# First layer's front in token halves: the second half's front woven between the first half's expert units, its weights read a second time, the memory keys of layer 1 moved

## The chip, the cores and the metric

The kernel runs on one core of one Trainium2 chip. The metric is the device time of one execution in microseconds (us). TensorE (PE) multiplies matrices, VectorE (DVE) and ScalarE (ACT) work on tiles, GpSimd (POOL) issues the indirect gathers and SyncE (SP) issues the other transfers.

## The reference, cut to what matters

Two decoder layers are computed for 256 tokens of width 1024 with 256 memory tokens. Layer 0 mixes tokens with gated linear attention (GLA) and stick-breaking attention, layer 1 with block attention and a linear recurrence. Both then attend to the memory and end in a product-key expert layer, where each token takes 16 experts in each of 8 heads, so 128 rows of `u` and `v` per token:

```python
q = (xi @ wq).reshape(Tb, PEER_HEADS, 2, PEER_DQ // 2)
s = jnp.einsum('thcd,hcnd->thcn', q, subkeys)
s1, i1 = lax.top_k(s[:, :, 0], K)
s2, i2 = lax.top_k(s[:, :, 1], K)
...
top_s, pos = lax.top_k(cand, K)
eidx = jnp.take_along_axis(cidx, pos, axis=-1)
g = jax.nn.softmax(top_s, axis=-1)
ue = u[eidx]
ve = v[eidx]
act = jax.nn.gelu(jnp.einsum('td,thkd->thk', xi, ue), approximate=False)
return jnp.einsum('thk,thkd->td', (g * act), ve)
```

GLA and stick-breaking attention are causal, so tokens 128 to 255 need the keys, the values and the GLA sums of tokens 0 to 127, and tokens 0 to 127 need nothing of the others. Everything behind the mixer works token by token, with the memory keys and values shared.

## The kernel before, in words

The 256 tokens are two halves of 128. The experts of a layer are 256 **units**, 128 for each half (`PAIRS`), 512 in all. A unit is one expert row for each of 128 tokens: POOL gathers 128 rows of 2048 floats (1.049 MB) from HBM into one of the eight arena slots (`SLOTS`, line 2140), DVE takes the dot product of `u` with the token (line 1755), ACT makes GELU, gain and a diagonal matrix (line 1119), and PE adds diagonal times `v` into PSUM (line 574, `mm`). A gather waits until the unit eight before it has left its slot. The gathers start when routing has written indices (`idxT`, line 1725), 32 units for each `idx_ready`; the routing of a pair of heads is a round of some eighty small DVE instructions (lines 1632 to 1725).

What comes ahead of the experts in a layer (normalisation, mixer, cross-attention, queries and key scores of the experts) is here called its **front**. In layer 0 the front is done for all 256 tokens at once, before any unit: GLA in levels, with projections between the levels (`LEVEL_FILL`), then the stick-breaking heads, the output projection, cross-attention (`cross`) and the expert queries (`peer`, jobs `pq` and `ps`). Its scratch lies in the arena, the expert queries in the last slot but one to be gathered into: POOL therefore waits for job `ps0.7` before the eighth gather (line 2137). In layer 1 the front runs per half, woven between the units of the other work: engines run the front as generators, and after each unit they take one step of each (`clock`, `until(g)` yields until unit `g` is done). The front of layer 1, half `t`, begins behind unit `LATER_FROM[t]`, that is 128 and 256, and the keys and values of layer 1's memory (`memory1`) are computed from unit `MEMORY_FROM` = 54.

Weights come in blocks of 2.097 MB through a ring of four places (`RING`); SP loads them in the order of `weight_blocks`, and each load waits until the block that held the place was last used (`load`, line 526). Layer 0 loads each block once, layer 1 once for each half. A PSUM result is a numbered job in one of eight banks (`psum_jobs`); a job waits for the bank's previous user.

Of the kernel before, what the change touches and what calls it, by code (L numbers as in the profile page):

```python
# [15 lines left out]
D = 1024  # L16
T = 256
M = 256
# [52 lines left out]

RECTS = ((0, 1, 16, 0), (1, 3, 8, 16), (4, 4, 4, 40), (8, 8, 1, 56))
CANDS = 64
LATE_EXP = 64
# [3 lines left out]
MEMORY_FROM = 54  # L78
LATER_FROM = (PAIRS, 2 * PAIRS)
LATER_RING = 3  # L80
FRONT_BANKS = 4
MO_ORDER = (0, 2, 1, 3, 4, 6, 5, 7)

# [34 lines left out]
def weight_blocks(d):  # L118


    out = []

    def keys(l):
        out.append((f"xk{l}", d[f"xk{l}"], f"xk{l}.1"))

    def values(l):
        out.append((f"xv{l}", d[f"xv{l}"], f"xv{l}.1"))

    def rest(l, end, mark):
        out.append((f"xq{end}", d[f"xq{l}"], f"xq{mark}"))  # L130
        out.append((f"xo{end}", d[f"xo{l}"], f"xo{end}.{3 if l == 0 else 1}"))
        for b in range(4):
            out.append((f"pq{end}{b}", d[f"pq{l}_{b}"], f"pq{end}.{2 * b + 1 if l == 0 else b}"))
            if b == l == 0:
                out.append((f"sub{end}", d["subkeys"][l], f"ps{end}.7"))

    out.append(("ev_qk", d["ev_qk"], "gk"))
    out.append(("ev_gv", d["ev_gv"], "gv1"))
    for n in ("sq", "sk", "sv", "gr"):
        out.append((f"ev_{n}", d[f"ev_{n}"], f"{n}1"))  # L140
    keys(0)
    out += [(f"ev_out{b}", d[f"ev_out{b}"], f"ev_out{2 * b + 1}") for b in range(2)]
    values(0)
    rest(0, "0", "0.1")
    keys(1)
    values(1)
    for t in range(TT):
        for n in ("rx", "mq", "mk", "mv", "rg"):
            out.append((f"od_{n}{t}", d[f"od_{n}"], f"{n}.{t}"))
        out += [(f"od_out{t}{b}", d[f"od_out{b}"], f"od_out{t}.{b}") for b in range(2)]  # L150
        rest(1, f"1{t}", f"1{t}")
    return out


def ring_places(blocks):

    last, uses, places = {}, {}, []
    first_late = [name for name, _, _ in blocks].index("xk1")
    for b in range(len(blocks)):
        s = b % RING if b < first_late else (b - first_late) % LATER_RING  # L160
# [6 lines left out]
XA_LAG, SB_LAG, MO_LAG = 2, 2, 2  # L167
LEVEL_FILL = ["sq0", "sq1", "sk0", "sk1", "sv0", "sv1", "gr0", "gr1"]
X_ROWS = ((0, 1), (2, 3), (), ())
MEM_LEVEL = 3  # L170
KEY_STEPS = (1, 3, 5, 7)


def psum_jobs():

    jobs = []

    def attention(score, flip, mix, heads, per_mix, lag, fill):


        for h in range(heads + lag + 1):
            if h < heads:
# [2041 lines left out]
```

## Time and profile before

| what | value |
|---|---|
| time, median of 3 runs | 1772.32 us (1768.85 to 1773.32) |
| profiled execution, its time | 1770.8 us |
| profiled execution, its span | 1768.3 us |
| busy in the span: PE, DVE, ACT, POOL | 77%, 56%, 39%, 36% |
| mean granted TensorE clock | 0.829 |
| moved by DMA | 638.98 MB, 361 GB/s over the span |

The span runs from the first to the last instruction; the time of the execution holds 2.5 us more. Busy shares are averages over stages that differ: in the first 300 us hardly anything is gathered, after that the transfers run at one rate to the end. So the table says little on what a change in one stage is worth; that is read by stage, from windows of the span.

### The profile page before, as it was taken

To read this page: it belongs to the slowest core of one execution; us is meant where nothing else is said; L and a number is where in the kernel's file an instruction comes from. 1 tells how busy PE (TensorE), PEld (TensorE's weight loads), DVE (VectorE), ACT (ScalarE), POOL (GpSimd) and SP (SyncE) were. 2 spreads that over 40 slices of the span, in tenths; PEclk is the share of its full clock that TensorE was granted. 3 is DMA by queue.
4 is the path that set the end of the run, shared out by engine and by line. 5 is a ranking of instruction groups with operands and counts; after the bars stand their busy time and mean duration, and the time that the engine had idled before them with its cause. 6 is when DMAs were issued, how large, how long until landed. Compare 5 with 4: busy or idle time off the path is not lost.

```text
span 1768.3 us, 22015 instructions
## 1 busy us (share of the span) xinstructions
PE 1364.8 (77%) x7624; PEld 638.5 (36%) x7624; DVE 988.4 (56%) x2410; ACT 689.3 (39%) x1947; POOL 630.5 (36%) x516
## 2 busy tenths in 40 slices
PE   6999989756587766978789668978788576766666
PEld 4766768511121112634356113535355121111111
DVE  3344225799854445474446884574448965445443
ACT  1224241233444334464443344564533443333332
POOL 0000001135442464334243444333333456555652
PEclk9999999967787967989799667988899866666666
DMA  8231223699999999999999999999999999999996
GB/s 333 101 138 48 96 77 144 283 421 420 421 421 419 418 421 421 412 421 423 420 421 421 420 418 418 420 422 422 414 409 372 411 420 421 421 421 422 420 422 281
DMA packets 82222, 638.98 MB, mean 361 GB/s; under 512 B 9264, under 2 KB 9536, under 8 KB 10432
## 3 DMA queue, kind: packets, MB, share of 16 engines
q0 software_dynamic: 73728, 536.90, 73.5%
q1 hardware_dynamic: 8384, 100.68, 14.0%
q8 instruction: 60, 0.98, 0.2%
q14 instruction: 50, 0.41, 0.1%
HBM read 636.50 MB, written 1.05 MB: 361 GB/s over the span
## 4 chain that ended last, share of the span: by engine, by line
PE 39%; DMA 28%; DVE 15%; ACT 8%; issue 6%; POOL 3%; POOLq 0%; ACTq 0%; DVEq 0%; PEldq 0%
PE psum L574 39%; DMA arena<-in_experts,idxT 28%; DVE arena L1755 8%; POOL arena L2140 3%; ACT cst L1119 2%; ACT L1119 1%; ACT gains L1119 1%; ACT sqb L1119 1%; ACT gelus L1119 1%; DVE red L1724 1%; ACT L1124 1%; ACT ring L1119 1%; DVE hT L1839 0%; ACT arena L1119 0%; DVE cst L1716 0%
## 5 line engine op out<-in xcount | busy, mean ns | idle before, releaser
L574 PE MATMUL psum<-arena,cst 64*64 64x512 f32 (+1 forms) x4148 | 751.9, 805 | 369.6 <-ACT cst L1119 365.9
L2140 POOL DMA_INDIRECT arena<-in_experts,idxT x512 | 630.3, 1231 | 1110.4 <-PE psum L574 734.9
L1755 DVE CUSTOM_DVE_ANT_0 arena<-arena,xrow 128x1024 f32<-128x1024 f32 x512 | 619.0, 1222 | 375.0 <-DMA arena<-in_experts,idxT 372.9
L574 PEld LDWEIGHTS psum<-arena,cst 64*64 64x64 f32 (+1 forms) x4148 | 141.6, 161 | 858.8 <-ACT cst L1119 795.0
L1119 ACT ACTIVATE gelus<-red 128x1 f32<-128x1 f32 x512 | 102.9, 201 | 619.5 <-DVE red L1755 614.2
L574 PE MATMUL psum<-hT,ring 128*128 128x128 f32 (+1 forms) x1824 | 302.1, 322 | 3.1 <-DVE hT L1555 3.1
L574 PEld LDWEIGHTS psum<-hT,ring 128*128 128x128 f32 x1824 | 265.5, 196 | 86.7 <-issue 68.7
L1119 ACT ACTIVATE cst<-cst,gains 128x128 f32<-128x128 f32 x512 | 206.3, 403 | 17.1
L1119 ACT ACTIVATE gains<-gelus,gateT 128x1 f32<-128x1 f32 x512 | 150.8, 295 | 17.0
L1119 ACT ACTIVATE arena<-psum 128x512 f32<-128x512 f32 (+3 forms) x51 | 27.2, 542 | 170.8 <-PE psum L574 170.8
L574 PE MATMUL psum<-mixT,ring 128*128 128x128 f32 (+1 forms) x416 | 65.0, 311 | 0.0
L574 PEld LDWEIGHTS psum<-mixT,ring 128*128 128x128 f32 x416 | 58.0, 191 | 18.3 <-issue 15.1
L1119 ACT ACT_TABLE_LOAD x43 | 55.2, 1283 | 0.8
L574 PE MATMUL psum<-ring,hT 128*128 128x512 f32 x96 | 45.4, 619 | 0.0
L1119 ACT ACTIVATE ring<-psum 128x512 f32<-128x512 f32 x28 | 16.6, 596 | 71.4 <-PE psum L574 51.1
L1119 ACT ACTIVATE sqb<-xT 128x512 f32<-128x512 f32 x24 | 14.6, 627 | 73.7 <-DVE xT L1563 36.4
L574 PE MATMUL psum<-arena 64*128 64x128 f32 (+4 forms) x256 | 39.0, 311 | 3.9 <-DVE arena L2047 2.4
L1755 DVE DVE_READ_ACCUMULATOR2_ANT red<- 128x1 f32 x512 | 41.8, 82 | 0.0
L574 PEld LDWEIGHTS psum<-arena 64*128 64x128 f32 (+2 forms) x256 | 28.3, 181 | 14.5 <-issue 8.0
L2059 DVE COPY_PREDICATED arena<-cst,psum 128x512 f32<-128x512 int32 x16 | 11.7, 730 | 39.0 <-PE psum L574 38.7
L574 PE MATMUL psum<-sqb,cst 128*128 128x128 f32 (+1 forms) x120 | 30.6, 409 | 2.2 <-ACT sqb L1119 2.2
L1845 DVE TENSOR_TENSOR xT<-xT,psum 128x512 f32<-128x512 f32 x8 | 5.5, 687 | 37.9 <-PE psum L574 20.1
(220 smaller groups left out, 832.2 us busy)
## 6 DMA issues: line engine op xcount, KB each, us to landing
ring<-in_pq SPq DMA_DIRECT2D x12, 2048.0 KB, 7.8
arena<-in_experts,idxT POOLq DMA_INDIRECT x512
ring<-in_od_out SPq DMA_DIRECT2D x4, 2048.0 KB
ring<-in_xq SPq DMA_DIRECT2D x3, 2048.0 KB
ring<-in_xo SPq DMA_DIRECT2D x3, 2048.0 KB, 7.7
ring<-in_xk SPq DMA_DIRECT2D x2, 2048.0 KB
ring<-in_ev_out SPq DMA_DIRECT2D x2, 2048.0 KB, 7.7
ring<-in_xv SPq DMA_DIRECT2D x2, 2048.0 KB
```

Of the source, the lines that this page charges most:

```text
L574: return nc.tensor.matmul(out, lhsT, rhs, start=start, stop=stop)
L1119: return nc.scalar.activation(out, in_, f, **k)
L1124: nc.scalar.add_instruction(mybir.InstLoadActFuncSet(name=nc.get_next_instruction_name(), engine=mybir.EngineType.Activation, act_func_set ...
L1724: link(V.tensor_reduce(eidx[:, cols], h_.rearrange("p (n c) j -> p n (c j)", c=2), X, ALU.add))
L1755: V.tensor_tensor_reduce(out=ut, in0=ut, in1=xrow[:, u // PAIRS, :], scale=1.0, scalar=0.0, op0=ALU.mult, op1=ALU.add, accum_out=dots[:, k ...
L1845: V.tensor_tensor(x2, x2, heads_of(o), ALU.add).then_inc(bank_free(name), 1)
L2059: ins = V.copy_predicated(attn[:, par].rearrange("p a t q -> p (a t) q"), msk, o.rearrange("p (n q) -> p n q", q=P))
L2140: nc.gpsimd.indirect_dma_start(slot[slot_of(u)], None, d["experts"], bass.IndirectOffsetOnAxis(ap=idxT[:, u:u + 1], axis=0))\
```

## The change

`FIRST_FROM` gives each half's front of layer 0 a place on the beat clock. Half 0 runs over beats -101 to 0, all before unit 0, with the memory keys and values of layer 0 among it; half 1 is woven behind unit 2 and onwards, in the places that layer 1's fronts have further on. Its projections stand behind units 4 to 31, four stick-breaking rounds behind 14 to 29, the GLA levels behind some 32 to 43, output projection to expert queries behind 48 to 98 (`tail`), its routing behind 88 to 122. `MEMORY_FROM` goes from 54 to 100. Every weight block of layer 0 but the memory's two is listed once for each half. In the ring only places 0 and 1 are used from `xq00` to `od_rx0`, since places 2 and 3 hold half 1's arrays. The masks of the GLA levels (0.52 MB) are read again for half 1, and the subkeys of layer 0 a second time. Three of the first half's four routing rounds are woven too: only that of the first pair of heads stands ahead of unit 0. POOL's wait for `ps0.7` goes.

```diff
-LATE_EXP = 64
...
-MEMORY_FROM = 54
+FIRST_FROM = (-101, 2)
+MEMORY_FROM = 100
 LATER_FROM = (PAIRS, 2 * PAIRS)
+TAIL_LAG = 2
 LATER_RING = 3
...
-    out.append(("ev_qk", d["ev_qk"], "gk"))
-    out.append(("ev_gv", d["ev_gv"], "gv1"))
-    for n in ("sq", "sk", "sv", "gr"):
-        out.append((f"ev_{n}", d[f"ev_{n}"], f"{n}1"))
-    keys(0)
-    out += [(f"ev_out{b}", d[f"ev_out{b}"], f"ev_out{2 * b + 1}") for b in range(2)]
-    values(0)
-    rest(0, "0", "0.1")
-    keys(1)
-    values(1)
+    for t in range(TT):
+        for n in ("sq", "sk", "sv", "qk", "gv", "gr"):
+            out.append((f"ev_{n}{t}", d[f"ev_{n}"], f"{n}.{t}"))
+        if t == 0:
+            out.append(("xv0", d["xv0"], "xv0.1"))
+            out.append(("xk0", d["xk0"], "xk0.1"))
+        out += [(f"out0{t}{b}", d[f"ev_out{b}"], f"out0{t}.{b}") for b in range(2)]
+        rest(0, t)
+    out.append(("xk1", d["xk1"], "xk1.1"))
+    out.append(("xv1", d["xv1"], "xv1.1"))
...
-        s = b % RING if b < first_late else (b - first_late) % LATER_RING
+        s = b % RING if b < early else b % 2 if b < late else (b - late) % LATER_RING
...
+                if s == 2 and b > AT["xv1"]:
+                    sp.wait_ge(k_norm, 4)
...
+                if BLOCKS[b][0] == "out010":
+                    full(sp, f"zr.1.{sb_rounds(1) - 1}")
+                    sp.dma_start(masks[1], d["consts"][:, at:NCONST]).then_inc(masks_in, 16)
...
+            def memory0():
+
+                g = FIRST_FROM[0]
+                yield from until(g + 6)
+                pe.wait_ge(summed, 1)
+                o, done = job("norm_mem")
+                mm(o[:, 0:T], ones, red[:]).then_inc(done, 1)
...
-            mixer_out("ev", 0)
-            cross(0)
-            peer(0)
-            ahead = fronts()
+            first = [mixer(0), breaking(0), gla(0), memory0(), tail(0, 0)]
+            for c in range(FIRST_FROM[0], 0):
+                clock[0] = c + 1
+                for f in first:
+                    next(f, None)
+            ahead = [mixer(1), breaking(1), gla(1), tail(0, 1), memory1(), laters()]
...
+                for p in range(sb_rounds(t) + 1):
+                    yield from until(g + 13 + 4 * p)
+                    if t:
+                        load_table(EXP_LN_SET)
+                    if p:
+                        weigh(p - 1)
+                    if p < sb_rounds(t):
+                        soften(p)
...
-                    if l == 0 and u == SLOTS - 1:
-                        full(pool, "ps0.7")
```

How the instructions stand on an engine is shown below at three places. A row is a line of the program, operation, tiles (out<-in), the shape of the output, in brackets the semaphores that it waits for, and xN for N alike. The line of `mm` is 574 before and 552 in the changed kernel.

The first place is the start of PE's program. `ring` holds the weights, `hT` the normalised tokens, `red` and `cst` the sums and the matrix of ones of a normalisation. First the kernel before, from its first product:

```order
L574 MATMUL psum<-red,cst 128x256 [waits summed,in_small]
L574 MATMUL psum<-hT,ring 128x256 [waits h_ready,w_loaded0]
L574 MATMUL psum<-hT,ring 128x256 [waits h_ready] x7
L574 MATMUL psum<-hT,ring 128x256 x24
L574 MATMUL psum<-hT,w_gg 16x256 [waits in_gate]
```

And the changed kernel:

```order
L552 MATMUL psum<-hT,cst 128x128 [waits half_sq_mix,in_small]
L552 MATMUL psum<-hT,cst 128x128 x3
L552 MATMUL psum<-hT,cst 128x128 [waits half_sq_mix]
L552 MATMUL psum<-hT,cst 128x128 x3
L552 MATMUL psum<-hT,ring 128x128 [waits half_ready_mix,w_loaded0]
L552 MATMUL psum<-hT,ring 128x128 [waits half_ready_mix] x7
L552 MATMUL psum<-hT,ring 128x128 x24
L552 MATMUL psum<-hT,ring 128x128 [waits w_loaded1]
L552 MATMUL psum<-hT,ring 128x128 x7
L552 MATMUL psum<-red,cst 128x256 [waits summed]
L552 MATMUL psum<-hT,ring 128x128 x24
```

The products are for 128 tokens instead of 256, and the product of the memory's normalisation (`red`, waits `summed`) stands behind 40 products, with nearly all of the front behind it. On DVE, the work that signals `summed` stands behind these first rows of the changed kernel, of which the third reads the mask constants and waits for `in_mem`, on which the mask, memory, gate and position transfers all count; the rows that follow make the rotary tables:

```order
L1416 SCALAR_TENSOR_TENSOR hT<-xT,vecs,rstdh 128x128 [waits half_root_mix,in_x,in_small]
L1416 SCALAR_TENSOR_TENSOR hT<-xT,vecs,rstdh 128x128 x7
L1755 CAST iota_bf<-cst 128x16 [waits in_mem]
L1735 CAST cosT<-sinT 128x256
```

The rotary tables came between the GLA levels before; they now stand ahead of the memory's sums.

The second place is PE between expert units. The rows of a unit are those with `arena,cst` (arena slot and diagonal, waits `weighed`). Before, the last key scores of layer 0's front (`ring,arena`) and the first units behind them:

```order
L574 MATMUL psum<-ring,arena 128x128 [waits psum_free5]
L574 MATMUL psum<-ring,arena 128x128 x3
L574 MATMUL psum<-arena,cst 64x512 [waits weighed,psum_free7,psum_free6]
L574 MATMUL psum<-arena,cst 64x512 x3
L574 MATMUL psum<-arena,cst 64x512 [waits weighed]
L574 MATMUL psum<-arena,cst 64x512 x3
```

So it goes on, the last two rows repeated, for over fifty units. The changed kernel about the fifteenth unit (`hT,ring` a projection of half 1, `hT,cst` with `sb_rem` and `ring,xrow` the products of a stick-breaking round, in which `ring` is scratch):

```order
L552 MATMUL psum<-hT,ring 128x128 x8
L552 MATMUL psum<-hT,cst 128x128 [waits psum_free3,sb_rem]
L552 MATMUL psum<-hT,cst 128x128
L552 MATMUL psum<-ring,xrow 128x128
L552 MATMUL psum<-hT,cst 128x128
L552 MATMUL psum<-ring 128x128
L552 MATMUL psum<-hT,cst 128x128 x2
L552 MATMUL psum<-ring,xrow 128x128
L552 MATMUL psum<-hT,cst 128x128
L552 MATMUL psum<-ring 128x128
L552 MATMUL psum<-arena,cst 64x512 [waits weighed]
L552 MATMUL psum<-arena,cst 64x512 x3
```

Before, no product stood between these units; now eight of a projection stand behind most units up to unit 31, and at each stick-breaking round further ones that wait for DVE (`sb_rem`).

The third place is SP's list of weight loads about the first gathers. Before (`psum_full` is the last use of the block that held the place):

```order
L526 DMA ring<-in_pq_1 128x4096 [waits psum_full5]
L526 DMA ring<-in_pq_2 128x4096 [waits psum_full0]
L526 DMA ring<-in_pq_3 128x4096 [waits psum_full3]
L526 DMA ring<-in_xk 128x4096 [waits psum_full3]
L526 DMA ring<-in_xv 128x4096 [waits psum_full5]
L526 DMA ring<-in_od_rx 128x4096 [waits psum_full1]
```

The changed kernel:

```order
L500 DMA ring<-in_pq_3 128x4096 [waits psum_full6]
L500 DMA ring<-in_ev_sq 128x4096 [waits psum_full1]
L500 DMA ring<-in_ev_sk 128x4096 [waits psum_full6]
L500 DMA ring<-in_ev_sv 128x4096 [waits psum_full5]
L500 DMA ring<-in_ev_qk 128x4096 [waits psum_full6]
L500 DMA ring<-in_ev_gv 128x4096 [waits psum_full7]
L500 DMA ring<-in_ev_gr 128x4096 [waits psum_full4]
L500 DMA ring<-in_ev_out 128x4096 [waits psum_full4]
L516 DMA hT<-in_consts 128x1024 [waits psum_full3]
L500 DMA ring<-in_ev_out 128x4096 [waits psum_full6]
L500 DMA ring<-in_xq 128x4096 [waits psum_full5]
L500 DMA ring<-in_xo 128x4096 [waits psum_full6]
```

Layer 0's blocks stand in the list a second time between its last query block and layer 1's memory block `in_xk`.

On POOL the first stretch was one gather that waits for `idx_ready`, six without a wait, one that waits for `ps0.7`, and is now one that waits for `idx_ready` and seven without a wait.

## Rows read from the trace of the kernel before

**Rows 1.** Page, part 3 and the line ahead: bytes moved, and the queue of the weights.

```profile
DMA packets 82222, 638.98 MB, mean 361 GB/s; under 512 B 9264, under 2 KB 9536, under 8 KB 10432
...
q1 hardware_dynamic: 8384, 100.68, 14.0%
```

**Rows 2.** Windows by stage: us, busy PE, PEld, DVE, ACT, POOL (count), PEclk, DMA share, GB/s.

```profile
0.00:301.00 301.00, 274.62 (x1216) 206.55 (x1217) 106.21 (x263) 82.41 (x159) 0.28 (x5) 0.99 0.34 130
301.00:340.00 39.00, 34.72 (x186) 30.45 (x184) 33.41 (x158) 8.07 (x17) 8.03 (x8) 1.00 0.59 231
340.00:653.00 313.00, 209.53 (x1068) 50.21 (x1068) 204.55 (x560) 125.85 (x388) 138.57 (x120) 0.77 1.01 420
653.00:1043.00 390.00, 304.49 (x2002) 151.04 (x2006) 237.53 (x580) 173.75 (x488) 150.15 (x128) 0.85 1.01 420
1043.00:1425.00 382.00, 306.72 (x2042) 156.14 (x2042) 239.64 (x580) 176.41 (x492) 148.37 (x128) 0.87 1.00 411
1425.00:1739.00 314.00, 218.80 (x1044) 38.70 (x1040) 157.06 (x256) 115.39 (x384) 183.15 (x128) 0.66 1.01 421
1739.00:1768.00 29.00, 15.90 (x80) 5.38 (x80) 10.01 (x16) 7.39 (x23) 1.90 (x1) 0.68 0.51 213
```

**Rows 3.** Timeline of POOL: start us, us, instruction, [idle before <-releaser]; first and eighth gather.

```profile
300.92 1.07 POOL L2140 DMA_INDIRECT arena<-in_experts,idxT  x1 [300.47 <-DVE idxT L1725]
...
337.46 1.41 POOL L2140 DMA_INDIRECT arena<-in_experts,idxT  x1 [28.01 <-PE psum L574]
```

**Rows 4.** Timeline of DVE, the end of the last expert units.

```profile
1753.85 1.22 DVE L1755 CUSTOM_DVE_ANT_0 arena<-arena,xrow 128x1024 f32<-128x1024 f32 x1 [1.17 <-DMA arena<-in_experts,idxT]
```

**Rows 5.** Timeline of DVE, the first and the last instruction of a routing round.

```profile
286.61 0.89 DVE L1632 MAX8 sqb<-psum 128x8 f32<-128x128 f32 x4 [15.35 <-PE psum L574]
...
300.46 0.18 DVE L1725 CAST idxT<-red 128x32 uint32<-128x32 f32 x1
```

**Rows 6.** Timeline of PE, the start of the first layer's front.

```profile
11.35 1.19 PE L574 MATMUL psum<-red,cst 128*128 128x256 f32 x2 [11.35 <-DVE red L1540]
14.08 17.05 PE L574 MATMUL psum<-hT,ring 128*128 128x256 f32 x64 [1.53 <-DVE hT L1555]
...
36.20 14.00 PE L574 MATMUL psum<-ring,hT 128*128 128x512 f32 x32
...
53.22 7.17 PE L574 MATMUL psum<-hT,ring 128*128 128x256 f32 x32
```

**Rows 7.** Timeline of SP's queue, and DMA issues of the stretch (KB each, us to landing).

```profile
6.93 0.44 SPq L537 DMA_DIRECT2D sinT<-in_positions  x1
...
sinT<-in_positions SPq DMA_DIRECT2D x1, 128.0 KB, 26.2
```

**Rows 8.** Timeline of DVE: memory sums (first, last of seven), rotary tables (first, last of ten).

```profile
80.60 0.42 DVE L1536 TENSOR_TENSOR red<-sqb 128x256 f32<-128x256 f32 x1
...
83.56 0.42 DVE L1540 TENSOR_TENSOR red<-red,sqb 128x256 f32<-128x256 f32 x1
...
92.79 0.29 DVE L2000 CAST cosT<-sinT 128x256 f32<-128x256 int32 x1
...
96.98 0.29 DVE L2013 TENSOR_SCALAR cosT<-cosT 128x256 f32<-128x256 f32 x1
```

**Rows 9.** Timeline of PE, woven products and expert units of layer 1.

```profile
1285.37 1.09 PE L574 MATMUL psum<-arena,cst 64*64 64x512 f32 x8
1286.39 2.05 PE L574 MATMUL psum<-ring 128*128 128x128 f32 x16
1288.37 1.09 PE L574 MATMUL psum<-arena,cst 64*64 64x512 f32 x8
```

**Rows 10.** Timeline of ACT, a table load between two functions.

```profile
745.89 1.28 ACT L1119 ACT_TABLE_LOAD   x1
747.19 0.63 ACT L1119 ACTIVATE ring<-ring 128x512 f32<-128x512 f32 x1
```

**Rows 11.** Window of a stretch with woven work and four units (columns as in group 2).

```profile
743.00:758.00 15.00, 12.86 (x52) 4.25 (x52) 9.42 (x16) 13.01 (x24) 3.42 (x4) 0.98 1.01 422
```

More of the change, by code:

```diff
@@ new lines, in psum_jobs, with put @@
+def psum_jobs():
+    jobs, bank = [], {}
+    def put(names, banks):
+        for n, name in enumerate(names):
+            bank[name] = banks[n % len(banks)]
+            jobs.append(name)
+    accumulators, front = [0, 1, 2, 3], [4, 5, 6, 7]
+    for t in range(TT):
+        names = first_jobs(t)
+        put([n for n in names if n.startswith("zs")], accumulators[2:3])
+        put([n for n in names if n.startswith("zr")], accumulators[3:4])
+        put([n for n in names if n[:2] not in ("zs", "zr")], front + accumulators[:2] if t == 0 else front)
@@ L1095, in _ @@
                     previous = (l, t)
-            clock[0] = LAYERS * UNITS
-            for _ in ahead:
-                pass
             back(*previous)
@@ L1265, in memory_keys, with memory0 @@
+            def memory0():
+                g = FIRST_FROM[0]
+                l1 = small[:, 16:20]
+                yield from until(g + 3)
+                act.wait_ge(in_mem, 64)
+                for q in range(4):
+                    fn(sqb[:, 2 * q * T:(2 * q + 2) * T], flat(memT[:, 2 * q:2 * q + 2, :]), ACT.Square).then_inc(squared, 1)
+                act.wait_ge(in_small, 32)
                 link(fn(l1, vec("lam"), ACT.Abs))
@@ L1492, in _ @@
-            for i in range(2):
-                head_squares(0, "xk", knT, key_tmp[0], i)
-            head_roots(0, "xk", key_tmp[0])
-            cross(0)
-            peer(0)
-            ahead = fronts()
+            first = [mixer(0), breaking(0), gla(0), memory0(), tail(0, 0)]
+            for c in range(FIRST_FROM[0], 0):
+                clock[0] = c + 1
+                for f in first:
+                    next(f, None)
+            ahead = [mixer(1), breaking(1), gla(1), tail(0, 1), memory1(), laters()]
@@ L1502, in _ @@
                     closed.append((l, t))
-            clock[0] = LAYERS * UNITS
-            for _ in ahead:
-                pass
             rows_out(*closed[-1], closed[-2])
@@ L2112, in _ @@
[L2112 to L2125 removed]
+            first = [mixer(0), breaking(0), gla(0), memory0(), tail(0, 0)]
@@ new lines, in _ @@
+            for c in range(FIRST_FROM[0], 0):
+                clock[0] = c + 1
+                for f in first:
+                    next(f, None)
+            for n in range(4):
+                route_early(0, n)
+            copied(dve, "xr00.0", "xr00.1")
+            ahead = [mixer(1), breaking(1), gla(1), tail(0, 1), memory1(), laters()]
+            closed = []
+            for l in range(LAYERS):
+                for t in range(TT):
+                    experts(l, t, ahead, closed)
+                    closed.append((l, t))
```

1601 lines of the change are left out of this document (705 added, 896 removed).

## The prediction

> **What bounds the kernel now.** I read the windows by stage first [rows 2]. From 340 us to 1739 us the DMA share is 1.00 or 1.01 in every stage, at 411 to 421 GB/s, while PE, DVE and ACT have room: from 653 to 1043 us, with layer 1's front of the first half woven in, PE is busy 304 of 390 us. The kernel is bound by its transfers there, and what a unit's arithmetic costs is hidden. The two ends are different. Up to 301 us the rate is 130 GB/s and PE is busy 274.6 of 301 us: the front of layer 0 is a PE stage, in which nothing but weights moves. From 301 to 340 us the rate is 231 GB/s, and POOL's timeline says why [rows 3]: the first gather is issued at 300.92 us, once the indices are there, seven go at once, and the eighth stands 28.01 us behind PE until 337.46 us (the wait for `ps0.7`). Behind the last unit's data, at 1753.85 us [rows 4], come 14.4 us of arithmetic and the store to the span's end of 1768.3 us.
>
> So the span is: time to the first gather, plus bytes still to move divided by a rate, plus a tail. Of the 638.98 MB [rows 1], 0.130 x 301 + 0.231 x 39 = 48 MB have moved by 340 us; the other 591 MB take until 1753.85 us, 1414 us, which is 418 GB/s. I use that rate below. It already holds a thinner stage at 411 GB/s.
>
> **The first gather in the changed kernel.** It comes when half 0's front has made the scores of the first pair of heads and one routing round is through. A round takes 286.61 to 300.46 us on DVE, 14 us, and the gather is out 0.5 us later [rows 5, 3]. PE's products up to those scores, from the order of the changed kernel:
> - 9.5 blocks of 32 products with 128 columns (sq, sk, qk, gr, two of output, xq, xo, one and a half of pq). Eight such products take 2.02 us [rows 9], between the 1.98 us from one start to the next and the 2.05 us of the row; a block is 8.07 us, together 76.7 us.
> - sv and gv, eight products of 512 columns each: 32 records of sixteen products were 14.00 us [rows 6], so 14.0 us for the two.
> - the memory's keys and values keep their width of 256 tokens: 32 products of 256 columns at 7.17 us for 16 [rows 6], 14.3 us, and 16 of 512 columns, 14.0 us.
> - some 120 small products at 0.25 us and a few wider ones: 32 us.
>
> That is 151 us. Before, PE was busy 274.6 us, so the half front is not half of it; the memory's share and the small products' stay.
>
> PE starts somewhat sooner. Its first block began at 14.08 us, 2.7 us behind the first product at 11.35 us [rows 6]; with half the width I take 12.7 us. Then comes a new wait. The memory's normalisation product stands after 40 products, so PE reaches it at 12.7 + 8.07 + 2.0 = 22.8 us. DVE makes its sums only after an instruction that waits for every transfer counted on `in_mem`, and after the rotary tables. The last of these transfers is issued at 6.93 us and lands 26.2 us later, at 33.1 us [rows 7]; its place in SP's list hasn't moved. The ten rotary instructions run from 92.79 to 97.2 us, 4.4 us, and the seven sums from 80.60 to 84.0 us, 3.4 us [rows 8], with 0.4 us for the instruction ahead: 41.3 us. PE, and everything queued behind it there (the rest of sk, sv, qk), stands for 18.5 us. Before, that product was placed behind six projections, where the sums were long done.
>
> Other waits: before, 301 - 274.6 - 11.35 = 15 us of idle PE were left in the whole front. Chains of dependent steps (normalisations, softmax) are shorter with half the columns but have less beside them; I take 14 us, between none and twice that. First scores: 12.7 + 151.4 + 18.5 + 14 = 197 us, bounds 183 and 222 us (the upper one with 10 us of PE at a lower clock after the stall). Plus 14.3 us: **the first gather is issued at 211 us**, bounds 197 and 236 us. The eighth follows at once, as nothing of the front lies in its slot any more.
>
> **What is added to move.** Second readings: 14 blocks of 2.097 MB (sq, sk, sv, qk, gv, gr, two of output, xq, xo, four pq) = 29.4 MB, masks 0.52 MB, subkeys 1.05 MB: 30.9 MB, so 669.9 MB in all. By the first gather 16 blocks (33.6 MB), inputs (4.2 MB) and subkeys (1.05 MB) are in: 39 MB. The other 631 MB at 418 GB/s take 1509 us.
>
> **What the weave costs.** The gap G is time in which no transfer can run after the first gather. Three places count.
>
> (1) Start. PE ends half 0's front some 11 us behind the first gather and only then takes its first unit, at about 228 us. Eight gathers and two weight blocks, 12.6 MB or 30 us of transfers, are free to run in these 17 us: no gap.
>
> (2) Units 4 to 31. With eight products behind each unit PE takes 3.00 us for a unit (from 1285.37 to 1288.37 us [rows 9]). The transfers take (1.049 + 2.097/4)/0.42 = 3.74 us in the same time. PE is faster, until a stick-breaking round is added: scores 0.9, remainders 2.4, output 0.6 us in four units make 4 x 3.0 + 3.9 = 15.9 us, and two table loads on ACT of 1.28 us [rows 10], which hold the next unit's GELU, some 2.2 us more. 18.1 us stand against 15.0 us of transfers, 3 us in each of four rounds, 12 us. Eight slots hold 20 us of gathers, so part is absorbed. DVE, with three routing rounds spread over units 1 to 24, is at 1.31 + 3 x 14.1/24 = 3.1 us for a unit, and 0.3 us for the rounds' own work: under 3.74 us.
>
> (3) Units 32 to 43, GLA levels, with few weights to load: I put the chain of DVE, PE and ACT at 3.6 us for a unit, against 2.49 us of transfers, and two output blocks (10 us) that fill a part.
>
> Against this speaks a stretch of before with table loads and projections between the units: from 743 to 758 us ACT is busy 13.0 of 15 us and PE 12.9, and the transfers still run at 422 GB/s [rows 11]. The slots took that up. So G lies between 0 and 35 us (12 + 12 x 1.1 + 10 for waits I have not seen); I take 8 us, nearer to that row.
>
> The moved memory keys cost the same work and bytes at units 100 to 126 instead of 54 to 80, among half 1's routing; those units have little else on PE, and I cost the move at nothing. Without that cover it would be about 24 us of PE work. Half 1's indices are ready about unit 116, needed by the gather for unit 128 eight units ahead, at 120: four units of margin.
>
> **Sum.** 211 + 1509 + 8 + 14.4 = 1742 us of span. The profiled execution took 1770.8 us for a span of 1768.3 us, and the median is 1.5 us above that: 1742 + 2.5 + 1.5 = **1746 us**, 26 us less than 1772.3.
>
> **Rivals.**
> - *The weave takes more than the slots hold.* PE or ACT falls behind in units 4 to 43, or half 1's routing misses unit 120, and the queue of gathers runs dry. For: 18.1 against 15.0 us in the rounds, and in the first window of gathers PE's queue runs in order, so one late remainder delays the units behind it. Against: [rows 11]. It decides from G = 34 us, where the span is 211 + 1509 + 14.4 + 34 = 1768; at 45 to 65 us the time is 1783 to 1803 us, slower than before. Between 29 and 39 us there is no change that can be told.
> - *The front doesn't shrink.* Half the tokens, but the stall of 18.5 us, full memory products and exposed chains. With the 8 us of G nothing is gained from a first gather at 237 us on, and at 260 us the time is 1795 us. These take 26 and 49 us of waits more than I count, where the whole front of before had 15.
> - *No gap and a short front.* First gather at 197 us, G = 0: 1724 us. For: transfers at share 1.00 in all woven stages of before [rows 2].
> - *Table loads with a drain.* The order shows 14 loads in the first 35 units. In the trace a load at 745.89 us lasts 1.28 us and the next function starts at 747.19 us, with nothing between [rows 10]. If ACT stood as long again around each load, 1.28 us, that would be 18 us, and if all of it held the units, 1764 us. The Trainium skill ("ScalarE: Activation LUTs", What ACT_TABLE_LOAD costs) states a drain of about 1380 ns behind each load of 1283 ns; by it 14 loads are an estimated 19 us more, and the time 1765 us. The trace agrees with it on the load and shows no drain.
>
> **How the numbers follow.** Forecast, DMA-bound weave behind a front of about 211 us (1728 to 1764 us): 0.61. Shorter, under 1728 us: 0.10. Drain: 0.02. Overfull weave: 0.19, of it 0.06 within 0.3% of no change (5.3 us, about what a measurement of this kernel can tell from none), 0.10 slower, 0.03 faster. Front that doesn't shrink: 0.08, of it 0.06 slower and 0.02 within. Together faster 0.61 + 0.10 + 0.02 + 0.03 = 0.76, same 0.08, slower 0.16. The range 1722 to 1785 us leaves out about 0.05 below and 0.11 above.
>
> **What would show it.** Right: first gather near 211 us with the eighth behind it at once; a PE wait of 18 us at about 23 us, released by DVE's sums; 670 MB moved; DMA share 1.0 from 220 us on, with dips only between units 14 and 43 (about 260 to 370 us); a tail of 14 us. Wrong: a first gather past 240 us; a DMA share under 0.9 over any 100 us behind it; POOL waiting for indices at unit 128 or PE waiting for weights in the ring of two places.

## The result

The changed kernel takes 1763.24 us in the median (1759.51 to 1764.95, 5 runs), the kernel before 1772.57 us beside it: a ratio of 0.9948, 95% interval 0.9936 to 0.9961. It is faster by 9 us, where 26 us were forecast. The profiled execution took 1762.49 us, with a span of 1760.5 us against the 1742 us of the sum.

Most terms stand in the trace as they were worked out. First the page, then POOL's timeline (columns as in [rows 3]) and the dot product of the last unit (as in [rows 4]):

```profile
DMA packets 84824, 670.05 MB, mean 381 GB/s; under 512 B 9552, under 2 KB 9824, under 8 KB 11360
```

```profile
212.77 1.07 POOL L1972 DMA_INDIRECT arena<-in_experts,idxT  x1 [212.32 <-DVE idxT L1542]
...
221.60 1.76 POOL L1972 DMA_INDIRECT arena<-in_experts,idxT  x1 [0.30 <-issue]
230.43 0.94 POOL L1972 DMA_INDIRECT arena<-in_experts,idxT  x1 [7.06 <-PE psum L552]
```

```profile
1746.06 1.23 DVE L1572 CUSTOM_DVE_ANT_0 arena<-arena,xrow 128x1024 f32<-128x1024 f32 x1 [1.23 <-DMA arena<-in_experts,idxT]
```

The second readings make it 670.05 MB. The first gather is issued at 212.77 us instead of 300.92 us [rows 3], the eighth stands right behind it, and the ninth waits 7.06 us for PE's first unit. Behind the last unit's data at 1746.06 us come 14.4 us to the span's end, as before. What is left is the stretch between: 1533 us from the first gather to the last unit's data, where the sum had 1509 + 8.

The windows from the first gather on (columns as in [rows 2]) show where the difference lies:

```profile
212.80:320.00 107.20, 90.14 (x579) 54.46 (x578) 77.71 (x294) 49.04 (x115) 32.85 (x32) 0.89 1.01 419
320.00:420.00 100.00, 77.87 (x521) 41.72 (x522) 54.05 (x112) 45.19 (x124) 30.15 (x28) 0.88 0.90 337
420.00:540.00 120.00, 97.71 (x698) 57.21 (x696) 58.05 (x121) 53.56 (x144) 43.15 (x38) 0.91 1.00 409
540.00:660.00 120.00, 99.06 (x594) 44.15 (x592) 94.25 (x305) 51.23 (x146) 50.18 (x43) 0.98 1.01 423
660.00:1040.00 380.00, 294.10 (x1954) 151.61 (x1954) 230.11 (x566) 168.40 (x468) 133.97 (x118) 0.84 1.01 418
1040.00:1420.00 380.00, 301.72 (x2046) 154.68 (x2042) 240.42 (x582) 177.02 (x492) 148.00 (x130) 0.88 1.01 413
1420.00:1740.00 320.00, 217.66 (x1040) 36.42 (x1032) 159.13 (x258) 115.94 (x386) 174.36 (x127) 0.68 1.01 421
```

Up to 320 us and from 540 us on the rates are those of before [rows 2]. Between 320 and 420 us the core moves 337 GB/s, 8.1 MB less than at 418, which is 19 us; the next window, at 409 GB/s, loses 3 us more. That is the gap G: 24 us over the whole stretch (1533 - 1509), not 8. Two finer windows part the 19 us: the stretch with the third and the fourth stick-breaking round, and the one behind it with the GLA levels.

```profile
311.00:352.60 41.60, 37.64 (x226) 23.19 (x223) 20.39 (x42) 20.34 (x44) 8.90 (x8) 0.96 0.82 313
352.60:402.00 49.40, 32.65 (x227) 12.92 (x226) 30.87 (x65) 23.80 (x72) 16.07 (x16) 0.83 0.95 350
```

At 313 and 350 GB/s they lose some 10 and 8 us.

### The profile page after: what moved, and what is told of

The parts are those of the page before. It is cut to its first block, busy times and chain, and to the rows that moved or that the text cites. A ratio compares the mean times of both kernels' runs of the same rounds, so it can differ in the third digit from the quotient of the medians.

```text
span 1760.5 us, 24052 instructions
## 1 busy us (share of the span) xinstructions
PE 1362.5 (77%) x8582; PEld 690.5 (39%) x8582; DVE 981.8 (56%) x2437; ACT 715.7 (41%) x1987; POOL 612.9 (35%) x516
## 2 busy tenths in 40 slices
DMA packets 84824, 670.05 MB, mean 381 GB/s; under 512 B 9552, under 2 KB 9824, under 8 KB 11360
## 4 chain that ended last, share of the span: by engine, by line
PE 44%; DMA 25%; DVE 15%; ACT 9%; issue 4%; POOL 2%; SPq 0%; POOLq 0%; ACTq 0%; DVEq 0%; PEldq 0%
PE psum L552 43%; DMA arena<-in_experts,idxT 24%; DVE arena L1572 7%; ACT cst L1008 2%; ACT L1008 2%; POOL arena L1972 2%; DMA sinT<-in_positions 2%; ACT gains L1008 1%; ACT ring L1008 1%; ACT gelus L1008 1%; DVE hT L1416 1%; DVE red L1541 1%; DVE cst L1533 1%; ACT sqb L1008 1%; DVE cst L1539 1%
## 5 line engine op out<-in xcount | busy, mean ns | idle before, releaser
L1972 POOL DMA_INDIRECT arena<-in_experts,idxT x512 | 612.7, 1197 | 1118.2 <-PE psum L552 842.9
L552 PE MATMUL psum<-arena,cst 64*64 64x512 f32 (+1 forms) x4102 | 707.8, 772 | 350.8 <-ACT cst L1008 349.1
L552 PEld LDWEIGHTS psum<-hT,ring 128*128 128x128 f32 x2368 | 286.6, 199 | 99.4 <-issue 97.4
L552 PE MATMUL psum<-hT,ring 128*128 128x128 f32 x2368 | 308.5, 288 | 3.7 <-DVE hT L1416 3.7
L1008 ACT ACTIVATE ring<-psum 128x512 f32<-128x512 f32 (+2 forms) x64 | 37.1, 584 | 160.0 <-PE psum L552 149.9
L552 PEld LDWEIGHTS psum<-mixT,ring 128*128 128x128 f32 (+1 forms) x592 | 69.1, 191 | 25.6 <-issue 24.7
L1416 DVE SCALAR_TENSOR_TENSOR hT<-xT,vecs,rstdh 128x128 f32<-128x128 f32 x96 | 26.3, 345 | 49.0 <-ACT rstdh L1008 49.0
L552 PEld LDWEIGHTS psum<-ring 128*128 128x128 f32 (+1 forms) x360 | 42.9, 205 | 21.3 <-issue 17.7
L552 PE MATMUL psum<-ring 128*128 128x128 f32 (+1 forms) x360 | 49.9, 302 | 0.7 <-ACT ring L1008 0.7
L1449 DVE MAX8 sqb<-ring 128x8 f32<-128x128 f32 x60 | 14.2, 282 | 48.1 <-ACT ring L1008 48.1
```

Source lines behind the costliest of these rows:

```text
L552: return nc.tensor.matmul(out, lhsT, rhs, start=start, stop=stop)
L1008: return nc.scalar.activation(out, in_, f, **k)
L1416: V.scalar_tensor_tensor(hh[:, c, :], half(xT, t)[:, c, :], gain[:, c:c + 1], rstdh[:], ALU.mult, ALU.mult)\
L1449: step(V.max(s16[:, h, 0:8], src(h)))
L1972: nc.gpsimd.indirect_dma_start(slot[slot_of(u)], None, d["experts"], bass.IndirectOffsetOnAxis(ap=idxT[:, u:u + 1], axis=0))\
```

## What PE does in the two places

PE and DVE at the start (PE as in [rows 6]; line 1763 of DVE is the last of the memory's sums):

```profile
12.80 11.21 PE L552 MATMUL psum<-hT,ring 128*128 128x128 f32 x80 [1.30 <-DVE hT L1416]
43.18 1.22 PE L552 MATMUL psum<-red,cst 128*128 128x256 f32 x2 [19.18 <-DVE red L1763]
```

```profile
35.48 0.17 DVE L1755 CAST iota_bf<-cst 128x16 bf16<-128x16 f32 x1 [21.00 <-DMA sinT<-in_positions]
...
42.70 0.42 DVE L1763 TENSOR_TENSOR red<-red,sqb 128x256 f32<-128x256 f32 x1
```

The wait that was forecast is there: PE reaches the memory's product at 24.0 us and stands 19.18 us, until DVE has made the sums at 43.1 us. DVE's first row says what was late: it had waited 21.00 us for the positions, the last transfer that counts on `in_mem`.

PE between the units: where the first and the second stick-breaking round begin, and the third and the fourth (rows with `arena,cst` are units; `hT,cst` and the 64-row products with `ring` and `xrow` are scores and remainders, `mixT` the outputs):

```profile
275.94 1.09 PE L552 MATMUL psum<-arena,cst 64*64 64x512 f32 x8
...
294.02 1.09 PE L552 MATMUL psum<-arena,cst 64*64 64x512 f32 x8
...
311.15 1.09 PE L552 MATMUL psum<-arena,cst 64*64 64x512 f32 x8
...
314.72 0.48 PE L552 MATMUL psum<-ring,xrow 64*128 64x128 f32 x2
...
315.81 1.09 PE L552 MATMUL psum<-arena,cst 64*64 64x512 f32 x8
...
326.05 0.61 PE L552 MATMUL psum<-hT,cst 128*128 128x128 f32 x4
326.59 0.48 PE L552 MATMUL psum<-ring,xrow 64*128 64x128 f32 x2
327.01 0.49 PE L552 MATMUL psum<-hT,cst 128*128 128x128 f32 x2
...
329.73 0.43 PE L552 MATMUL psum<-mixT,xrow 128*64 128x128 f32 x2
...
330.75 1.09 PE L552 MATMUL psum<-arena,cst 64*64 64x512 f32 x8
...
334.07 0.38 PE L552 MATMUL psum<-ring 64*128 64x128 f32 x2
334.30 0.38 PE L552 MATMUL psum<-ring,xrow 64*128 64x128 f32 x2
...
352.58 1.09 PE L552 MATMUL psum<-arena,cst 64*64 64x512 f32 x8
...
361.29 1.13 PE L552 MATMUL psum<-arena,cst 64*64 64x512 f32 x4 [6.23 <-ACT cst L1008]
```

From one round's last unit to the next it takes 18.1, 17.1, 19.6 and 21.8 us for four units (275.94, 294.02, 311.15, 330.75 and 352.58 us), 76.6 us in all; by the prediction 15.0 us of transfers stand against each, 60 in all. Scores take 1.1 us (314.72 to 315.81), remainders and outputs 4.7 us (326.05 to 330.75), 5.8 us in all where the prediction had 3.9. The steps of single products show one reason: where a 128-row product is followed by a 64-row one and that by a 128-row one, each starts 0.42 us behind the last (326.59 to 327.01); where 64-row products follow each other it is 0.22 us (334.07 to 334.30). In each round PE also stands once, until ACT is through with its step and makes the next unit's diagonal: 1.47, 1.29, 1.47 and 2.49 us. Behind the last of these waits the granted clock is 0.53 (341.4 to 345.0 us), and eight products take 3.6 us that take 2.05 elsewhere. Ahead of 361.29 us PE stands for 6.23 us, until ACT has made the GLA decays between two table loads; this wait lies behind the four rounds.

## The experiments

How far the gathers had come, counted on POOL's timeline from the first gather, in us behind it, is the measure of the weave in each run:

```
                 first at   40 later  128 later  last    time (median)  ratio to before, 95%
changed kernel    212.77     151.3      423.7   1517.6     1763.24     0.9948 (0.9936 to 0.9961)
e1 mem first      193.02     151.5      421.7   1512.5     1741.81     0.9838 (0.9823 to 0.9852)
e2 no tables      212.81     159.3      433.1   1527.0     1769.14     0.9975 (0.9964 to 0.9986)
e3 no tri         212.69     142.6      416.8   1508.6     1750.87     0.9876 (0.9861 to 0.9891)
e4 reread eighth  211.69     148.7      420.7   1513.5     1750.95     0.9875 (0.9860 to 0.9890)
f1 fewer tables   212.56     151.5      426.9   1516.7     1761.93     0.9940 (0.9927 to 0.9954)
f2 lag            212.78     150.6      428.5   1523.7     1766.89     0.9974 (0.9963 to 0.9986)
f3 lag and mem    193.45     151.5      427.8   1520.0     1747.91     0.9869 (0.9850 to 0.9888)
h1 mem mid        190.07     148.8      423.1   1513.1     1738.85     0.9820 (0.9801 to 0.9838)
d1 double tri     212.94     156.9      430.5   1522.9     1766.07     0.9964 (0.9950 to 0.9977)
k2 order          212.98     147.4      420.5   1513.0     1756.32     0.9904 (0.9887 to 0.9920)
k1 order and mem  190.56     148.6      421.2   1513.4     1735.67     0.9784 (0.9767 to 0.9802)
```

The profiled execution is one of several, and its last column of gathers can stand a few us off the median of the times; effects under 3 us are read from the trace and not from the times.

**e1, the memory's transfers first.**

```diff
+            sp.dma_start(sinT[:].bitcast(I32), d["positions"].to_broadcast([P, T])).then_inc(in_mem, 16)
+            sp.dma_start(memT[:], d["memT"]).then_inc(in_mem, 16)
+            sp.dma_start(cst[:, at:NCONST], d["consts"][:, at:NCONST]).then_inc(in_mem, 16)
+            sp.dma_start(w_rg[:], d["rg_gates"]).then_inc(in_mem, 16)
             load(1)
-            sp.dma_start(cst[:, at:NCONST], d["consts"][:, at:NCONST]).then_inc(in_mem, 16)
             load(2)
-            sp.dma_start(memT[:], d["memT"]).then_inc(in_mem, 16)
             load(3)
-            sp.dma_start(w_rg[:], d["rg_gates"]).then_inc(in_mem, 16)
-            sp.dma_start(sinT[:].bitcast(I32), d["positions"].to_broadcast([P, T])).then_inc(in_mem, 16)
```

> The positions, memory, masks and gate transfers are issued ahead of the second to fourth weight block, nothing else is changed. My theory: the 19.2 us in which TensorE waits for the memory sums at 24 us is a plain loss. The four transfers land near 20 us, the sums end near 28 us, the wait falls to 2 to 6 us, the first gather goes from 212.8 to 196 to 200 us, and all of it is kept: the time falls by 12 to 16 us, to about 1749 us. Rival: the weights that now come later take the wait's place, or the lost time comes back in the weave: gain under 5 us, 1758 to 1763 us.

PE's timeline of e1:

```profile
24.61 3.67 PE L552 MATMUL psum<-hT,ring 128*128 128x128 f32 x16 [4.37 <-DMA ring<-in_ev_sk]
28.12 0.60 PE L552 MATMUL psum<-red,cst 128*128 128x256 f32 x2
```

The wait for the sums is gone; a wait of 4.37 us for the block `sk` is left. The first gather comes 19.75 us earlier, and the time falls by 21 us, more than the 12 to 16 that were expected: all of the front's gain is kept, as the sum has it (a first gather earlier by so much ends the kernel earlier by so much). The wait had also cost clock. The granted clock behind it, in windows of the changed kernel from 43.2 us and of e1 from 28.1 us, where the same 25 products run:

```profile
43.20:47.00 3.80, 3.80 (x16) 3.62 (x17) 2.21 (x5) 2.50 (x5) 0.00 (x0) 0.50 0.00 0
47.00:51.30 4.30, 4.30 (x37) 4.30 (x37) 2.79 (x9) 1.59 (x3) 0.00 (x0) 0.91 0.00 0
```

```profile
28.10:33.90 5.80, 5.80 (x52) 5.75 (x51) 4.25 (x9) 4.09 (x6) 0.00 (x0) 1.00 1.01 427
```

Behind 19 us of idleness PE runs 3.8 us at 0.50, the lower of its two levels, and needs 8.1 us for these products; in e1 it needs 5.8 us at 1.00. (e1 pays a part of this elsewhere: behind its wait of 4.37 us the eight products at 24.61 us take 3.5 us, at a granted clock of 0.51.) This is what the Trainium skill describes ("TensorE: Matmul & The Clock Gate", What's actually happening): the low rate is the state that idleness falls back to, and work releases it. The trace agrees.

**e2, rounds without exponentials.** Half 1's `weigh` and `soften` use copies, and their table load is left out:

```diff
-                    fn(stick[:, 0:width], o[:, 0:width], ACT.Exp).then_inc(bank_free(f"zr.{t}.{p}"), 1)
+                    fn(stick[:, 0:width], o[:, 0:width], ACT.Copy if t else ACT.Exp).then_inc(bank_free(f"zr.{t}.{p}"), 1)
...
-                    link(fn(a, a, ACT.Exp, scale=-1.0))
-                    fn(a, a, ACT.Ln, bias=1.0).then_inc(sb_soft, 1)
+                    link(fn(a, a, ACT.Copy if t else ACT.Exp, scale=-1.0))
+                    fn(a, a, ACT.Copy if t else ACT.Ln, bias=1.0).then_inc(sb_soft, 1)
...
-                    if t:
-                        load_table(EXP_LN_SET)
```

> In the second half's four stick-breaking rounds the exponentials and logarithms are replaced by copies, so that no activation table is loaded for them (the computation of these weights is left out, all instructions but the table loads remain). Theory A, ScalarE's table loads hold the units: up to 10 loads of 1.28 us go, the gap between 320 and 420 us shrinks by 5 to 10 us, 1753 to 1758 us. Theory B, TensorE's own products in the rounds hold them: under 2 us, 1761 to 1764 us.

Neither theory: the time rises by 6 us, and the 40th gather behind the first is 8 us later. The edit did not do what it was meant to. Other functions (the first half's routing, the GLA gates) had shared the tables that the rounds loaded, and now loaded their own: 16 loads instead of 17 between the first gather and 420 us, three of them in one step of ACT. ACT's and PE's timelines of e2:

```profile
342.60 1.28 ACT L1008 ACT_TABLE_LOAD   x1
...
344.32 1.28 ACT L1008 ACT_TABLE_LOAD   x1
...
346.05 1.28 ACT L1008 ACT_TABLE_LOAD   x1
```

```profile
348.36 1.99 PE L552 MATMUL psum<-arena,cst 64*64 64x512 f32 x8 [5.05 <-ACT cst L1008]
```

Three loads in one step hold the next unit's diagonal until PE has stood 5.05 us. So loads cost time where ACT's step becomes longer than PE's work beside it; whether the loads of the changed kernel do so was left to f1.

**e3, fewer products; d1, more.** e3 leaves out the six products with the triangle and the ones matrix in each round of half 1; d1 makes six more of them (each is overwritten by the next):

```diff
-                                mm(o[:, columns_of(i, kt)], const("tri"), rem[:, columns_of(i, kt)], True, False)
-                                if kt < t:
-                                    mm(o[:, columns_of(i, kt)], ones, rem[:, columns_of(i, t)], False, False)
+                                if t == 0:
+                                    mm(o[:, columns_of(i, kt)], const("tri"), rem[:, columns_of(i, kt)], True, False)
...
+                                for _ in range((2 - kt) * t):
+                                    mm(o[:, columns_of(i, kt)], const("tri"), rem[:, columns_of(i, kt)], True, True)
```

> In the second half's four stick-breaking rounds the six products with the triangle and the ones matrix of each round are left out (the remainders are not summed). Theory B, TensorE's own products hold the units there: some 1.7 us a round, 4 to 7 us in all, 1756 to 1759 us. Theory A, ScalarE holds them: under 2 us, 1761 to 1764 us.

> The opposite of e3: in each of the second half's four stick-breaking rounds six products with the triangle are made once more (24 in all; each is overwritten by the one behind it, so the result is the reference's). If TensorE's work in these rounds sets when units end and slots come free, the time rises by about what e3 took away, 8 to 13 us over 1763, to 1771 to 1776 us. If TensorE had room there, under 3 us, to 1766 us at most.

A round's remainders and outputs in e3, and the start of the remainders in d1:

```profile
322.34 0.49 PE L552 MATMUL psum<-ring,xrow 64*128 64x128 f32 x2
...
323.42 0.43 PE L552 MATMUL psum<-mixT,xrow 128*64 128x128 f32 x2
...
324.44 1.09 PE L552 MATMUL psum<-arena,cst 64*64 64x512 f32 x8
```

```profile
329.06 1.05 PE L552 MATMUL psum<-hT,cst 128*128 128x128 f32 x8
330.04 0.48 PE L552 MATMUL psum<-ring,xrow 64*128 64x128 f32 x2
```

In e3 remainders and outputs take 2.1 us (322.34 to 324.44) instead of 4.7, 10.4 us less in four rounds; the 40th gather is 8.7 us earlier and the time falls by 12 us. In d1 four products of one shape take 1.0 us (329.06 to 330.04), about 0.25 us each, so the 24 more are some 6 us; the 40th gather is 5.6 us later, the span 5.5 us longer. The expectation had put them at the price of e3's (8 to 13 us); like products behind like ones are cheaper. The median of the times rose by only 2.8 us, which taken by itself is what the rival (room on PE, under 3 us) had; it is the traces, with 5 to 7 us at every count of gathers, that speak for PE. Work on PE in the rounds is passed on to the gathers nearly one to one in both directions: PE sets the pace there, with its waits for ACT.

**e4, the second reading cut to an eighth.** Of each of half 1's 14 blocks one column in eight is loaded:

```diff
+                if AT["pq003"] < b < AT["xk1"]:
+                    dst, src = dst[:, :, 0:src.shape[2] // 8], src[:, :, 0:src.shape[2] // 8]
                 sp.dma_start(dst, src).then_inc(w_loaded[s], 16)
```

> The second reading of layer 0's 14 weight blocks loads one column in eight (the second half then multiplies with what lay in the ring): 25.7 MB less, all instructions remain. If transfers bounded every stage behind the first gather, 25.7 MB at 418 GB/s are 61 us, 1702 us. My theory: from the first gather to about unit 60 the engines are the slower side, so that the transfers saved there only become idle time; the gain is about half, 25 to 38 us, 1725 to 1738 us. If the whole woven half is bound by the engines, under 10 us, above 1753 us.

Windows of e4 from its first gather to its 129th:

```profile
211.70:320.00 108.30, 92.80 (x600) 55.75 (x598) 81.38 (x303) 51.28 (x121) 34.53 (x33) 0.94 0.89 325
320.00:420.00 100.00, 77.31 (x542) 41.90 (x534) 54.15 (x109) 45.38 (x124) 31.10 (x29) 0.90 0.84 301
420.00:540.00 120.00, 98.18 (x666) 58.31 (x662) 53.72 (x114) 51.19 (x138) 42.10 (x36) 0.87 0.89 335
540.00:632.00 92.00, 82.54 (x504) 40.51 (x503) 79.55 (x282) 41.74 (x115) 35.58 (x32) 0.98 1.00 404
```

25.7 MB less to move, 61 us at 418 GB/s, bring the 128th gather behind the first 3.0 us forward, and the time falls by 12 us, less than even the half that was expected. The transfers simply run thinner, at 325, 301, 335 and 404 GB/s, while the engines are as busy as in the changed kernel. So up to 540 us, with DMA shares of 0.84 to 0.89, this stretch isn't bound by its transfers; from there on the share is 1.00 in e4 too. For the 128 units with half 1's front e4 takes 421 us. The changed kernel moves 168.6 MB between the same two gathers (398 GB/s over 423.7 us), 403 us at 418 GB/s: its transfers need nearly as long as the engines, and the second reading costs little. (Why the times gained 9 us more than this stretch shows is open; the profiled span gained 5.4 us.)

**f1, loads really gone.** As e2, with half 1's GLA gates and decays as copies too.

> As e2, and the exponentials and logarithms of the second half's GLA gates and decays are copies too (their values are left out), so that loads really go: of 16 between the first gather and 420 us about 10 remain. If each load stands ahead of a unit's GELU and holds TensorE, 6 loads of 1.28 us are some 8 us, 1753 to 1757 us. If the loads lie beside TensorE's work, under 2 us, 1761 to 1765 us.

PE's timeline of f1: a unit of the first round, the last units of the first and the second round, and the wait for the decays:

```profile
286.22 1.74 PE L552 MATMUL psum<-arena,cst 64*64 64x512 f32 x8 [2.90 <-ACT cst L1008]
...
297.42 1.09 PE L552 MATMUL psum<-arena,cst 64*64 64x512 f32 x8
...
313.19 1.09 PE L552 MATMUL psum<-arena,cst 64*64 64x512 f32 x8
...
361.39 3.53 PE L552 MATMUL psum<-arena,cst 64*64 64x512 f32 x16 [3.37 <-ACT cst L1008]
```

11 loads remain of 17 (the expectation counted 16). The time is 1.3 us less, within what the times can tell, and the 40th gather is where it was. But this doesn't show that the loads lie beside PE's work, since they cost and gain in different places. The second round has lost its two loads: it takes 15.8 us instead of 17.1, and PE's wait of 1.29 us in it is gone. The wait for the decays falls from 6.23 to 3.37 us, about the two loads of 1.28 us that stood around them. In the first and the third round, however, two of the loads that are left stand in one step of ACT (at 282.36 and 283.90 us, and at 319.89 and 321.43 us); there PE waits 2.90 us instead of 1.47, and the rounds take 21.1 and 22.7 us instead of 18.1 and 19.6. The two sides cancel by the 40th gather. So loads hold PE here by about their length where they lengthen ACT's step, and what all of them cost together is open, since no run is without the pairs. The rival with a drain behind each load is answered by the timelines: in e2's rows above a load at 342.60 us lasts 1.28 us, and the next function starts at 343.89 us.

**f2 and f3, steps a beat apart.** In half 1's rounds ACT's step comes a beat later, DVE's two, PE's two, and GLA and the tail one:

```diff
-                    yield from until(g + 13 + 4 * p)
+                    yield from until(g + 13 + t + 4 * p)
...
-                    yield from until(g + 14 + 4 * p)
+                    yield from until(g + 14 + 2 * t + 4 * p)
...
-                    yield from until(g + 15 + 4 * p)
+                    yield from until(g + 15 + 2 * t + 4 * p)
```

> Nothing is left out or added. In the second half's stick-breaking rounds ScalarE's step comes one beat later behind TensorE's, VectorE's one more, TensorE's next one again, so that a waiting step finds its input done; GLA and all behind it come one beat later. If the loss in units 16 to 40 is made by engines that wait in order for each other within one beat, the gap shrinks by 4 to 10 us, 1753 to 1759 us. If it is the sum of TensorE's own work in these units, the work only moves, 1761 to 1766 us.

> f2 with the earlier memory transfers of e1. The two edits touch different stages, so their effects add: e1's 1742 us less what f2 gains, 1732 to 1738 us if the waits in order are the cause, 1740 to 1745 us if not.

f2 takes 3.7 us more than the changed kernel, f3 6.1 us more than e1, both above what was expected for either case. The 40th gather isn't moved, the 128th comes 5 to 6 us later. The edit gains nothing, but it doesn't decide on my theory that engines lose time by waiting for each other within a beat, since the waits didn't go: from the first gather to 420 us PE stands 45.3 us for ACT's diagonals in f2 and 38.5 in the changed kernel, and there are 21 table loads instead of 17.

**h1, memory between the blocks.** The four transfers stand behind `load(1)`, and the memory's product at beat 13 instead of 6, with the steps that follow it seven beats later too.

> The memory's transfers stand between the second and the third weight block, and the product of the memory's normalisation seven beats later, behind the projections sk and sv; nothing is left out. In e1 two waits for transfers of 1.4 and 4.4 us were left ahead of the first projections. If they go, the first gather comes 4 to 6 us earlier than e1's 193.0 us, at 187 to 189 us, and the time is 1736 to 1739 us. If a wait for the sums or for sv takes their place, 1741 to 1745 us.

```profile
30.41 5.42 PE L552 MATMUL psum<-ring,hT 128*128 128x512 f32 x12 [2.72 <-DMA ring<-in_ev_sv]
...
38.66 0.59 PE L552 MATMUL psum<-red,cst 128*128 128x256 f32 x2
```

A wait of 2.72 us for `sv` (and one of 1.2 us for a block of `pq` later) takes the place of the two waits for blocks; the first gather comes at 190.07 us, 3 us and not 4 to 6 ahead of e1's, and the time falls by 3 us. That the time lies within the expectation and the first gather doesn't is luck: the 3 us are no more than the times can tell.

**k2 and k1, fewer changes of shape.** For the later key tile the 64-row product comes first:

```diff
+                                if t and kt:
+                                    mm(o[:, columns_of(i, kt)], skT[kt][rows_of(h), h // 2, :], q, True, False)
+                                    last = mm(o[:, columns_of(i, kt)], const("tri"), rem[:, columns_of(i, kt)], False, True)
+                                    continue
```

> In the remainder products of the second half's rounds the 64-row product of the later key tile comes ahead of its 128-row product, so that TensorE changes between the two shapes 4 times a round instead of 8; the sums are the same. If the change of shape is what made these ten products take 3.7 us where I counted 2.4, they now take about 2.9 us, 3 us less in four rounds, and the time is 1758 to 1761 us. If not, they still take 3.6 us or more and the time is 1762 to 1765 us.

> h1 with the order of k2. The effects add: 1734 to 1737 us if the change of shape costs as said, 1738 to 1740 us if not.

The remainders of a round in k2 (up to the first output product at 328.21 us):

```profile
325.11 0.61 PE L552 MATMUL psum<-hT,cst 128*128 128x128 f32 x4
325.65 0.48 PE L552 MATMUL psum<-ring,xrow 64*128 64x128 f32 x2
...
326.29 0.94 PE L552 MATMUL psum<-hT,cst 128*128 128x128 f32 x6
...
328.21 0.43 PE L552 MATMUL psum<-mixT,xrow 128*64 128x128 f32 x2
```

The ten products take 3.1 us instead of 3.7 (326.05 to 329.73 in the changed kernel), 2.3 us in four rounds; the 40th gather is 3.9 us earlier, and the time falls by 7 us, more than was expected. Some 1.6 us of the 3.9 aren't the order's: in the fourth round the clock stayed at 1.00 behind the wait of 2.49 us (339.9 to 341.9 us), so that its eight products took 2.0 us and not 3.6. In k1 the same order on h1 gives 3 us by the times. The trace doesn't show it: k1's rounds are some 0.6 us shorter each, but its units come to them 2 us later behind the first gather than h1's, and 40th and last gather are where h1 has them (148.6 and 148.8, 1513.4 and 1513.1 us). k1 has the lowest time of all: 1735.67 us, 37 us less than the kernel before and 28 us less than the changed one.

## Why the prediction was wrong, by its steps

- **The first gather**, 211 us, measured 212.77 us. Right, with its parts: the wait of 18.5 us (19.18), its place (22.8 us; 24.0) and its cause (e1); products (155.5 us for 151.4) and other waits (11 us for 14) were each off by a few us, and that these nearly cancel is luck. That rivals like "the front doesn't shrink" are out follows from this.
- **Bytes, the eight gathers at once, the tail**: 669.9 MB (670.05), no wait for `ps0.7`, 14.4 us (14.4). Right.
- **The weave**: this is the step that failed. "So G lies between 0 and 35 us ...; I take 8 us, nearer to that row." It was 24 us, within its own bounds; what failed is the choice of 8. The mechanism named in place (2), PE's rounds against the transfers, is the one that e3, d1 and k2 show, and the rounds' own cost was nearly right: 76.6 us for the four where the sum has 4 x 18.1 = 72.4, so 17 us behind the 60 us of transfers where it had 12. (A round's products take 5.8 us instead of 3.9, above all those that change shape; the rest differs in both directions.) The term that was mis-sized is what the slots take up. By the rate of 313 GB/s 10 of these 17 us are lost to the transfers, so the slots take up some 7, and behind the rounds 8 us more are lost up to 402 us. There lie PE's wait of 6.23 us for the decays, which stands only in the upper bound ("10 for waits I have not seen"), and the GLA levels of place (3). These were faster than it says, 3.0 us for a unit (361.29 to 397.75 us for twelve) instead of 3.6, but no weight block was issued between 352.04 and 420.39 us to fill the time beside gathers of 2.49 us; the two output blocks had been issued before.
- **Why 8 was taken.** [rows 11] shows 15 us in which the transfers ran full although PE was slow. Eight slots hold 20 us of gathers, so a stretch as short as this can run full while the engines fall behind; the row couldn't speak for rounds that last 80 us. In the changed kernel the rate was still 419 GB/s up to 320 us, with the first two rounds in it, and fell from 311 us on.
- **The model behind the sum.** Bytes over 418 GB/s takes each stretch as bound by its transfers, with gaps to be added. e4 shows that the woven half is bound by the engines up to some 540 us and that the transfers happen to need nearly as long: 421 against 403 us from the first gather to the 129th, which is 18 of the 24 us. The prediction makes no engine sum for these 128 units beside its byte sum.
- **Table loads**: 2.2 us a round were counted as held. PE's waits for ACT in the rounds were 1.3 to 2.5 us, and f1's second round, without loads, is 1.3 us shorter. Near enough, though the sum leaves out the loads around the decays.
- **Moved memory keys, routing of half 1**: 423 GB/s from 540 to 660 us, as the prediction had it; the transfers are the bound there.

The sum made again: 1.8 us by the first gather and 16 us by G bring the span from 1742 to 1760.5 us. The time beside the span was 2.0 us and not 2.5, and the median lies 0.8 us above the profiled execution instead of 1.5: 1763.2 us.

## What to carry to other kernels

When work is woven under transfers, make two sums for the stretch, one of bytes and one of the busiest engine with its waits, and take the larger; a short window at full rate only shows what the buffers hold. A wait at the head of a stage that nothing overlaps came back in full here when it was removed (19.75 us of first gather, 21 us of time), so look there before in the dense part. Before blaming an engine that looks crowded, take its work away, and then look in the trace at where the work went: 24 products fewer gained 12 us, while six table loads fewer gained in two places what the rest, now in pairs, lost in two others.

## What the hardware showed that I had not expected

A 128x128 product on 64 rows that stands between products on 128 rows costs nearly twice its time in a run of its kind: 0.42 us from start to start against 0.22 us. Putting like shapes side by side took a round's ten products from 3.7 to 3.1 us without a change of work. The Trainium skill has a rule without a number that bears on it ("TensorEngine Tiling (Array Packing)", Key Properties): changing the tiling mode drains TensorE. The trace agrees in that each change costs time, and k2 shows how much here; a drain as such is not seen in it.
